# A fused hybrid encoder layer: another order of ScalarE's evictions around the query, key and value projections, and queries normed on GpSimd

## The chip, the cores and the metric

The kernel runs on 1 core of one Trainium2 chip. The metric is the device time of one execution in microseconds; before the change it is 776.61 us, the median of three runs (775.46 to 776.95).

## The reference

One encoder layer over 512 tokens of width 1024: a Hyena long convolution beside a grouped-query attention, a cross attention to 256 memory tokens, and a two-level mixture of 16 experts. All data are fp32. The part that matters here is the grouped-query attention (8 query heads, 2 key heads of 64 columns; `q`, `k`, `v` and the convolution's input `u_hy` are columns of one projection `h @ w_in`):

```python
q = rope_2d(rms_norm(q.reshape(B, L, N_Q_HEADS, HEAD_DIM), q_norm), row, col)
k = rope_2d(rms_norm(k.reshape(B, L, N_KV_HEADS, HEAD_DIM), k_norm), row, col)
...
s = jnp.einsum('bkgqd,bksd->bkgqs', qblk, kt).astype(jnp.float32) * scale
p = jax.nn.softmax(s, axis=-1).astype(vt.dtype)
return jnp.einsum('bkgqs,bksd->bkgqd', p, vt)
```

The norm of a query is one number for each token and head. It scales a whole row of scores, so it may be applied to the query before the scores, or to the row of scores afterwards.

## The kernel before

Tokens lie on the 128 partitions in four tiles (`TT` = 4). Each fp32 matmul is done as three in a rounded format: an operand is split into a high part (a copy on ScalarE) and a low part (the rest), and high by high, high by low and low by high are added up in PSUM. There is no planner: the order of each engine's work is written out by hand, engines meet at semaphores, and each engine's queue is run in order.

**Weights.** They come in pieces of 512 KB, numbered over the whole kernel (`pieces`): 8 to 11 are `v` of the convolution, 12 to 15 its first gate `g1`, 16 to 19 the queries `q`, 20 and 21 the keys and values `kv`, 22 to 25 the second gate `g2`, 26 on the output projection. SyncE loads them in order into a ring of three buffers (`load_piece`, L540); piece 22 has a buffer of its own, `w_raw_extra`, and before its load SyncE waits until the last forward transform, `("fwd", 1, 1, 3)`, has been computed. The load of a piece waits until the piece before it in the same buffer has been used. ScalarE makes the high part (`weight_hi`, L792). The low part is made by VectorE (`weight_lo`, L1256), or, for the pieces in `ADDED` (16 to 25), thus: ScalarE writes the negated high part into `w_lo` (L795), and GpSimd issues a second load of the piece, which adds to it (`add_piece`, L651). TensorE waits for both parts (`wait_low`) and multiplies (`chunk_jobs`, L2158).

**The stage that is changed.** TensorE's order there is: forward transforms of the convolution's second order (L2096) with the pieces of `q` between them, then piece 19, `kv` (20, 21), three pieces of `g2` (22 to 24), the transposes of the first keys and queries (`kT`, `qT`, L2103), piece 25, and then 32 attention steps (one tile of 128 queries of one head each: scores `S`, transposed probabilities `PT`, output `O`). The results of `q` and of `kv` lie in the same four PSUM banks, 4 to 7, one for each tile of tokens, so a tile of `kv` waits until ScalarE has evicted that tile of `q` (a square, L911, and a copy, L912). The first results of `g2` lie in these banks too, and wait for the evictions of `kv` (L917, L918). ScalarE's own order there is: pieces 20 and 21, the second row of the last transform (`evac_second`, L779), piece 22, a root for the memory's keys (`head_rms`, L784, with an activation table to load), four tiles of `q`, pieces 23 and 24, four tiles of `kv`, piece 25, roots of the query and key norms.

**Queries.** VectorE rotates each tile (`roped`, L1540 to L1544), sums the squares (L1599 for the queries, L1568 for the keys), takes reciprocals of the roots, and norms and rotates the keys. The queries' inverse norms are not applied to the queries: `gqa_max` finds the row maximum (L1648) and multiplies it by the inverse norm (L1649), and `gqa_exp` (L978) has the inverse norm as its scale. ScalarE copies the high parts of queries and keys (L930, L939), VectorE subtracts for the low parts (L1573, L1611). Then VectorE does the second half of the convolution's last filter (`filtered(1, 1)`, from L1498), the outer taps of two tiles of `g2` (`outer_taps`, L1387, L1391), three maxima, and two tiles of taps more. GpSimd has little to do: after piece 25 it adds the two halves of an identity (L657), and squares each head's output (L663).

In the attention steps, bank 6 is for `O`, bank 7 for the convolution's transposes, and the others go round for `S` and `PT`. `HR_STEPS` says after which steps the normed convolution rows are transposed (`hr`); each is split by ScalarE and VectorE and must be done before the output projection's products at the end of the stage.

Of the kernel before, what the change touches and what calls it, by code (L numbers as in the profile page):

```python
# [9 lines left out]
ALU = mybir.AluOpType  # L10
ACT = mybir.ActivationFunctionType
AX = mybir.AxisListType
# [20 lines left out]
NB = 28  # L33
MAXB = 24
SPARE = T
ADDED = range(16, 26)
AHEAD = 2
MAHEAD = 3
NHI = 6
# [17 lines left out]
for _name, _n in (("gq", HD), ("gk", HD), ("gmq", MHD), ("gmk", MHD), ("b_router", NG + NE),  # L57
# [5 lines left out]

GATE_STEPS = [1, 2, 3, 4]
INV_STEPS = [5, 7, 8, 9]
HR_STEPS = [23, 25, 27, 28]
Y_SQUARE_STEP = 11
Y_ROOT_STEP = 17
Y_NORM_STEP = 19
# [6 lines left out]


STAGE_BANKS = {"filt": lambda o, t, way: 2 * t + way, "mv": lambda j: 4 + j, "l1row": lambda o: (7, 0)[o], "l1": lambda o: (6, 1)[o],
               "spec": lambda o, h, r: 4 + SPEC_ORDER.index(r), "fwd": lambda o, h, r: r, "u": lambda c: (c % 4, 4 + c % 4)[c >= 4],
               "q": lambda i: 4 + i, "kv": lambda i: 4 + i, "zT": lambda r: r, "gT": lambda o, r: 2 + r % 2,  # L80
               "inv": lambda o, h, rp: 2 * h + rp, "kT": lambda j: 2 + j, "qT": lambda h: 2 + h}

# [66 lines left out]
def build(nc, a, out, xn_dram, y_dram):  # L151
    with ExitStack() as ctx:
# [141 lines left out]
        last_s = max(n for n, j in enumerate(jobs) if j[0] == "PT")  # L294
        for n, j in enumerate(jobs):
            if n == first_s:
                turn = 0
            if j[0] == "O":
                b = 6
            elif first_s < n < tail_s and j[0] in ("OT", "hr", "gT", "inv"):  # L300
                number[j] = len(number)
                b = 7
            elif j[0] in STAGE_BANKS and not first_s < n < tail_s:
                number[j] = len(number)
                b, turn = STAGE_BANKS[j[0]](*j[1:]), 4
            elif j[0] == "gates":
                number[j] = len(number)
                b = 7
            elif j[0] == "mk":
                number[j] = len(number)  # L310
                b = 6 + j[1]
            elif j[:2] == ("hT", 0):
                number[j] = len(number)
                b, turn = j[2] % 6, 0
            elif j[0] == "yT":
                number[j] = len(number)
                b = (6, 7, after[4], after[5])[j[1]]
            elif j[:2] == ("wout", 0):
                number[j] = len(number)
                b = after[j[2]]  # L320
                turn = b + 1
            else:
                number[j] = len(number)
                span = 6 if first_s <= n <= last_s else 8
                b, turn = turn % span, (turn + 1) % span
            place[j] = (b, uses[b])
            uses[b] += 1
            if n == last_s:
                after = [(turn + c) % 6 for c in range(6)]
# [48 lines left out]
        s_hrms = sem("head_rms_ready")  # L378
        s_abs = sem("filt_abs_ready")
        s_rope = sem("rope_ready")  # L380
        s_qhi = sem("q_hi_ready")
        s_qlo = sem("q_lo_ready")
        s_khi = sem("k_hi_ready")
# [117 lines left out]
        def wait_slot(eng, n):  # L501

            if n == extra_piece:
                eng.wait_ge(s_ab, 2)
                wait_filled(eng, ("fwd", 1, 1, 3))
            elif ring_turn(n) > 1:
                wait_used(eng, max(m for m in range(n) if ring(m) == ring(n)))

# [128 lines left out]
        def _(pool):  # L637
# [9 lines left out]
            pool.memset(a2[FF:P, 0:1], 0.0).then_inc(s_w3, 1)  # L647

            def add_piece(n):
                pool.wait_ge(s_wn, n - ADDED[0] + 1)  # L650
                pool.dma_start(piece_view(w_lo, n), pieces[n][3], accum_op=ALU.add).then_inc(added_ld[ring(n)], 16)  # L651

            for n in ADDED:
                add_piece(n)

            pool.wait_ge(s_ab, 4)
            pool.tensor_tensor(ident_pair[:], ident[:, 0:HD], ident[:, HD:P], ALU.add).then_inc(s_pair, 1)  # L657
# [77 lines left out]
        def _(act):  # L735
# [51 lines left out]
            def weight_hi(lo, n):  # L787

                for m in range(lo, lo + n):
                    act.wait_ge(ring_ld[ring(m)], 16 * ring_turn(m))  # L790
                    wait_slot(act, m)
                    act.activation(w_hi[ring(m)][:], w_raw[ring(m)][:], ACT.Copy).then_inc(s_wh, 1)  # L792
                    if m in ADDED:
                        act.wait_ge(s_wh, m + 1)
                        act.activation(w_lo[ring(m)][:], w_hi[ring(m)][:].bitcast(F32), ACT.Copy, scale=-1.0).then_inc(s_wn, 1)  # L795
# [89 lines left out]
            evac_second(("spec", 1, 0))  # L885
            weight_hi(12, 1)
            centre_tap(0)
            evac_second(("spec", 1, 1))
            weight_hi(13, 1)
            evac_z()  # L890
# [10 lines left out]
            z_half_hi(0)  # L901
            z_half_hi(1)
            evac_second(("fwd", 1, 0))
            weight_hi(20, 2)
            evac_second(("fwd", 1, 1))
            weight_hi(22, 1)
            head_rms(40, MT * MH, MHD, 1)
            for i in range(TT):
                job = ("q", i)
                wait_filled(act, job)  # L910
                act.activation(q_sq[:, i, :], bank(job)[:], ACT.Square).then_inc(s_qsq, 1)  # L911
                free(act.activation(qkv[:, i, 0:512], bank(job)[:], ACT.Copy), job)  # L912
            weight_hi(23, 2)
            for i in range(TT):
                job = ("kv", i)
                wait_filled(act, job)
                act.activation(k_sq[:, i, :], bank(job)[:, 0:NKV * HD], ACT.Square).then_inc(s_qsq, 1)  # L917
                free(act.activation(qkv[:, i, 512:768], bank(job)[:, 0:256], ACT.Copy), job)  # L918
            weight_hi(25, 1)
            head_rms(240, TT * NQ, HD, 2)  # L920
            head_rms(230, TT * NKV, HD, 3)
# [2 lines left out]
            act.activation(v_split[:, :, :, 0, :], qkv[:, :, 640:768].rearrange("p i (g d) -> p i g d", d=HD), ACT.Copy)\  # L924
                .then_inc(s_vhi, 1)

            def q_split_hi(i, roped_count):

                act.wait_ge(s_rope, roped_count)
                act.activation(q_split[:, i, :, 0, :], qkv[:, i, 0:512].rearrange("p (h d) -> p h d", d=HD), ACT.Copy)\  # L930
                    .then_inc(s_qhi, 1)

            q_split_hi(0, 1)
            q_split_hi(1, 2)
            q_split_hi(2, 3)
            q_split_hi(3, 4)
            act.wait_ge(s_rope, 5)
            for w in (0, 2):
                ins = act.activation(k_split[:, :, :, w, :], qkv[:, :, 512:640].rearrange("p i (g d) -> p i g d", d=HD), ACT.Copy)  # L939
# [33 lines left out]
            def gqa_exp(s):  # L973
                act.wait_ge(s_max, s + 1)
                if s >= NPR:
                    wait_filled(act, ("PT", s - NPR))
                c0 = column(s)
                free(act.activation(pr[:, s % NPR, :], bank(("S", s))[:], ACT.Exp, bias=small[:, 100 + c0:101 + c0],  # L978
                                    scale=small[:, 240 + c0:241 + c0],
                                    accum_out=small[:, 140 + c0:141 + c0]), ("S", s))  # L980

            def gqa_pt_hi(s):
# [243 lines left out]
        def _(dve):  # L1226
# [364 lines left out]
            filtered(1, 0, made)  # L1591
            spectrum(1, 1)
            last = multiplied(1, 1)
            for i in range(TT):
                wait_freed(dve, ("q", i))
            for i in range(TT - 1):
# [47 lines left out]
            def gqa_max(s):  # L1644
                wait_filled(dve, ("S", s))
                c0 = column(s)
                top = small[:, 100 + c0:101 + c0]
                link(dve.tensor_reduce(top, bank(("S", s))[:], AX.X, ALU.max, negate=True))  # L1648
                dve.tensor_tensor(top, top, small[:, 240 + c0:241 + c0], ALU.mult).then_inc(s_max, 1)  # L1649

            def gqa_lo(s):

# [1105 lines left out]
```

## Time and profile before

| | |
|---|---|
| runs | 775.46, 776.95, 776.61 us; median 776.61 us |
| the profiled execution | 778.07 us, of which the core's span is 776.2 us |
| mean granted TensorE clock | 0.971 |
| TensorE matmuls busy | 721.1 us (93%) |
| VectorE, ScalarE, GpSimd busy | 603.6 us (78%), 474.8 us (61%), 88.5 us (11%) |

Times in rows are from the start of the span. A row of the timeline names start, duration, engine, line, operation and tiles; in brackets stands how long the engine had been idle, and what ended that. A row of the chain is a piece of the work that, followed back from the last instruction, set the end. SPq and POOLq are the sequencers of SyncE and GpSimd.

### The profile page before, as it was taken

What the parts mean: (1) busy time and instruction counts of PE and PEld (TensorE: products, weight loads), DVE (VectorE), ACT (ScalarE), POOL (GpSimd) and SP (SyncE); (2) the same over time, 40 slices, a digit from 0 to 9 for tenths busy, and PEclk for the clock granted to TensorE, in tenths of its full rate; (3) what the DMA queues carried; (4) which work ended last, traced back from release to release, by engine and by line L of the source; (5) the groups of instructions that cost most, each with busy time, mean ns of one, the idle gap of its engine ahead of it and who ended that gap; (6) DMA issues with size and microseconds to landing.
All of it is one profiled execution on the core that took longest, in us unless ns stands there. A gap on an engine that the chain in (4) does not pass through costs nothing.

```text
span 776.2 us, 10776 instructions
## 1 busy us (share of the span) xinstructions
PE 721.1 (93%) x3602; PEld 598.2 (77%) x3602; DVE 603.6 (78%) x900; ACT 474.8 (61%) x703; POOL 88.5 (11%) x104
## 2 busy tenths in 40 slices
PE   4899999998899877989999999999999999999993
PEld 2666888887688766878786887888888888888872
DVE  5779669999776777454485678899989999999881
ACT  5954131546547787331675442888888888777782
POOL 0000000111100000000000002023222322222101
PEclk8999999999999999999999988999999999999997
DMA  8661111746620300023121875999999999999741
GB/s 290 182 135 47 55 54 50 144 106 137 135 82 1 109 2 1 28 81 109 55 83 61 326 297 193 419 362 377 384 365 373 374 384 372 373 369 383 292 155 22
DMA packets 34038, 150.66 MB, mean 194 GB/s; under 512 B 6063, under 2 KB 9903, under 8 KB 27856
## 3 DMA queue, kind: packets, MB, share of 16 engines
q1 hardware_dynamic: 25584, 134.42, 47.3%
q0 software_dynamic: 8416, 15.74, 9.4%
q8 instruction: 23, 0.38, 0.2%
q14 instruction: 15, 0.12, 0.0%
HBM read 145.94 MB, written 12.58 MB: 204 GB/s over the span
## 4 chain that ended last, share of the span: by engine, by line
PE 77%; DVE 8%; ACT 7%; DMA 4%; issue 2%; SPq 0%; POOL 0%; DVEq 0%; ACTq 0%; POOLq 0%
PE bank L2158 20%; PE bank L2577 11%; PE bank L2579 11%; PE bank L2578 11%; PE bank L2096 10%; PE bank L2103 3%; DMA slot<-in_w_down 2%; PE bank L2572 2%; PE bank L2171 1%; PE bank L2516 1%; ACT pr L1086 1%; PE bank L2491 1%; PE bank L2489 1%; PE bank L2490 1%; DMA w_raw<-in_w_in 1%
## 5 line engine op out<-in xcount | busy, mean ns | idle before, releaser
L2009 DVE TENSOR_TENSOR e_lo<-slot,e_hi 128x1024 fp32r<-128x1024 f32 x192 | 221.4, 1217 | 10.9 <-ACT e_hi L1136 10.9
L1136 ACT ACTIVATE e_hi<-slot 128x1024 fp32r<-128x1024 f32 x192 | 188.3, 1060 | 10.9 <-DMA slot<-in_w_down 6.3
L2577 PE MATMUL bank<-e_hi,hgT_hi 128*128 128x512 f32 x240 | 95.0, 396 | 0.3 <-DVE hgT_lo L2021 0.3
L2579 PE MATMUL bank<-e_hi,hgT_lo 128*128 128x512 f32 x240 | 93.6, 390 | 0.0
L2578 PE MATMUL bank<-e_lo,hgT_hi 128*128 128x512 f32 x240 | 93.4, 389 | 0.0
L792 ACT ACTIVATE w_hi<-w_raw 128x1024 fp32r<-128x1024 f32 x40 | 41.8, 1058 | 82.9 <-DMA w_raw<-in_w_in 52.8
L1256 DVE TENSOR_TENSOR w_lo<-w_raw,w_hi 128x1024 fp32r<-128x1024 f32 x31 | 37.6, 1221 | 32.8 <-ACT w_hi L792 32.6
L2577 PEld LDWEIGHTS bank<-e_hi,hgT_hi 128*128 128x128 f32 x240 | 45.2, 188 | 9.6 <-DVE hgT_lo L2021 0.7
L2579 PEld LDWEIGHTS bank<-e_hi,hgT_lo 128*128 128x128 f32 x240 | 45.0, 188 | 9.6
L2578 PEld LDWEIGHTS bank<-e_lo,hgT_hi 128*128 128x128 f32 x240 | 45.1, 188 | 8.8
L2577 PE MATMUL bank<-e_hi,gaT_hi 128*128 128x512 f32 x120 | 48.1, 401 | 0.0
L2579 PE MATMUL bank<-e_hi,gaT_lo 128*128 128x512 f32 x120 | 46.9, 391 | 0.0
L2578 PE MATMUL bank<-e_lo,gaT_hi 128*128 128x512 f32 x120 | 46.8, 390 | 0.0
L2158 PE MATMUL bank<-w_hi,hT_hi 128*128 128x512 f32 (+1 forms) x96 | 34.5, 359 | 4.0 <-ACT qkv L912 3.2
L2158 PE MATMUL bank<-hT_hi,w_hi 128*128 128x512 f32 x88 | 34.7, 395 | 0.0
L2103 PE MATMUL bank<-ident,pr 128*128 128x128 f32 x160 | 25.9, 286 | 9.2 <-ACT pr L978 7.8
L703 POOL DMA_INDIRECT out_dram<-eo,meta_i x16 | 25.6, 1597 | 77.3 <-ACT eo L1171 47.0
L2158 PE MATMUL bank<-hT_hi,w_lo 128*128 128x512 f32 x88 | 34.3, 390 | 0.0
L2158 PE MATMUL bank<-hT_lo,w_hi 128*128 128x512 f32 x88 | 34.3, 389 | 0.0
L2158 PE MATMUL bank<-w_hi,hT_lo 128*128 128x512 f32 (+1 forms) x96 | 34.0, 354 | 0.0
L2158 PE MATMUL bank<-w_lo,hT_hi 128*128 128x512 f32 (+1 forms) x96 | 34.0, 354 | 0.0
L1154 ACT ACTIVATE hgT_hi<-bank 128x512 fp32r<-128x512 f32 x28 | 15.2, 595 | 29.1 <-PE bank L2572 29.1
(431 smaller groups left out, 1705.1 us busy)
## 6 DMA issues: line engine op xcount, KB each, us to landing
slot<-in_w_down SPq DMA_DIRECT2D x16, 2048.0 KB, 17.0
slot<-in_w_gate SPq DMA_DIRECT2D x16, 2048.0 KB, 15.5
slot<-in_w_up SPq DMA_DIRECT2D x16, 2048.0 KB, 16.7
w_raw<-in_w_in SPq DMA_DIRECT2D x17, 512.0 KB, 3.6
w_lo<-in_w_in POOLq DMA_DIRECT2D x9, 512.0 KB, 5.9
w_raw<-in_w_out SPq DMA_DIRECT2D x8, 512.0 KB, 3.7
w_raw<-in_w_k_mem SPq DMA_DIRECT2D x4, 512.0 KB, 6.5
x_in<-in_x SPq DMA_DIRECT2D x4, 512.0 KB, 9.4
```

Source lines behind the costliest of these rows:

```text
L703: pool.indirect_dma_start(out[0], bass.IndirectOffsetOnAxis(ap=meta_i[:, q, 0:1], axis=0), eo[q][:], None, bounds_check=T - 1, oob_is_err= ...
L792: act.activation(w_hi[ring(m)][:], w_raw[ring(m)][:], ACT.Copy).then_inc(s_wh, 1)
L1136: act.activation(e_hi[buffer(b, j)][:], slot[slot_][:, 1024 * part:1024 * (part + 1)], ACT.Copy).then_inc(s_ehi, 1)
L1256: dve.tensor_tensor(w_lo[slot_][:], w_raw[slot_][:], w_hi[slot_][:].bitcast(F32), ALU.subtract)\
L2009: dve.tensor_tensor(e_lo[slot_][:, at_], slot[slot_][:, at_], e_hi[buffer(b, j)][:].bitcast(F32), ALU.subtract)\
L2096: ins = pe.matmul(dst, l, r, start=(n == 0), stop=(n == len(pairs) - 1))
L2103: ins = pe.transpose(bank(job)[:, n * width:(n + 1) * width], s, ident[:])
L2158: ins = pe.matmul(bank(job)[:, 0:width], left, right, start=(k == 0 and m == 0), stop=(final and m == 2))
L2572: ins = pe.transpose(banks[half][:, k * P:(k + 1) * P], hg[q][:, c:D:KT], ident[:])
L2577: pe.matmul(dst, act_hi, w_hi_, start=first, stop=False)
L2578: pe.matmul(dst, act_hi, w_lo_, start=False, stop=False)
L2579: return pe.matmul(dst, act_lo, w_hi_, start=False, stop=last)
```

## The change

Four things move or change:

- ScalarE's order: the root for the memory's keys goes to an early place, behind the first taps of the convolution; the last transform's second row is evicted ahead of piece 20; the tiles of `q` are evicted two by two, with piece 21 between them; then pieces 22 and 23, two tiles of `kv`, piece 24, two tiles of `kv`, piece 25.
- Piece 22: SyncE's load no longer waits for the last transform, ScalarE's copy does. The piece leaves `ADDED`; VectorE makes its low part before it rotates the queries.
- GpSimd multiplies each rotated tile of queries (128 x 512) by the inverse norms, in place; ScalarE's high parts of the queries wait for that. `gqa_max` loses its multiplication, `gqa_exp` its scale.
- PSUM and steps: `g2`'s results go to banks 0, 1, 6 and 7, the first queries' transposes to 4 and 5, the attention's banks start at 2, and the last `hr` goes from step 28 to 29.

```diff
-ADDED = range(16, 26)
+ADDED = (16, 17, 18, 19, 20, 21, 23, 24, 25)
...
-HR_STEPS = [23, 25, 27, 28]
+HR_STEPS = [23, 25, 27, 29]
...
-"u": lambda c: (c % 4, 4 + c % 4)[c >= 4],
+"u": lambda c: (0, 1, 2, 3, 4, 5, 6, 7, 0, 1, 6, 7)[c],
...
-"qT": lambda h: 2 + h}
+"qT": lambda h: 4 + h}
...
             if n == first_s:
-                turn = 0
+                turn = 2
...
             if n == extra_piece:
                 eng.wait_ge(s_ab, 2)
-                wait_filled(eng, ("fwd", 1, 1, 3))
...
             for n in ADDED:
                 add_piece(n)
+
+            pool.wait_ge(s_qinv, 1)
+            for i in range(TT):
+                pool.wait_ge(s_rope, i + 1)
+                x3 = qkv[:, i, 0:512].rearrange("p (h d) -> p h d", d=HD)
+                by = small[:, 240 + NQ * i:240 + NQ * (i + 1)].unsqueeze(2).to_broadcast([P, NQ, HD])
+                pool.tensor_tensor(x3, x3, by, ALU.mult).then_inc(s_scaled, 1)
...
                     wait_slot(act, m)
+                    if m == extra_piece:
+                        wait_filled(act, ("fwd", 1, 1, 3))
...
             centre_tap(0)
+            head_rms(40, MT * MH, MHD, 1)
             evac_second(("spec", 1, 1))
...
             evac_second(("fwd", 1, 0))
-            weight_hi(20, 2)
             evac_second(("fwd", 1, 1))
-            weight_hi(22, 1)
-            head_rms(40, MT * MH, MHD, 1)
-            for i in range(TT):
+            weight_hi(20, 1)
...
+            q_evac(0)
+            q_evac(1)
+            weight_hi(21, 1)
+            q_evac(2)
+            q_evac(3)
+            weight_hi(22, 2)
+            kv_evac(0)
+            kv_evac(1)
+            weight_hi(24, 1)
+            kv_evac(2)
+            kv_evac(3)
             weight_hi(25, 1)
...
-                act.wait_ge(s_rope, roped_count)
+                act.wait_ge(s_scaled, i + 1)
...
-                                    scale=small[:, 240 + c0:241 + c0],
...
             last = multiplied(1, 1)
+            weight_lo(22, 1)
...
-                link(dve.tensor_reduce(top, bank(("S", s))[:], AX.X, ALU.max, negate=True))
-                dve.tensor_tensor(top, top, small[:, 240 + c0:241 + c0], ALU.mult).then_inc(s_max, 1)
+                dve.tensor_reduce(top, bank(("S", s))[:], AX.X, ALU.max, negate=True).then_inc(s_max, 1)
```

## Rows read from the trace of the kernel before

**Rows 1.** The page's chain that ended last, shares of the span by engine.
```profile
PE 77%; DVE 8%; ACT 7%; DMA 4%; issue 2%; SPq 0%; POOL 0%; DVEq 0%; ACTq 0%; POOLq 0%
```

**Rows 2.** The chain in order of time: start us, us, what.
```profile
178.45 3.62 DMA w_raw_extra<-in_w_in
...
184.27 1.28 ACT L784
...
186.98 6.00 PE bank L2158 x48
193.00 6.63 DMA w_raw<-in_w_in
199.66 1.07 ACT w_hi L792
...
202.39 18.17 PE bank L2158 x72
...
258.52 0.77 ACT pr L978 x2
```

**Rows 3.** TensorE's waits, 140 to 240 us: us in total, times, longest.
```profile
PE bank L2158 <- ACT qkv L918: 3.7, 1, 3.7
PE bank L2158 <- ACT qkv L912: 3.2, 1, 3.2
```

**Rows 4.** Two stretches: busy time of each engine, then TensorE's granted clock, DMA share, GB/s.
```profile
187.00:198.80 11.80, 11.73 (x96) 11.52 (x96) 11.49 (x16) 4.77 (x8) 1.19 (x1) 1.00 0.70 133
...
202.40:210.00 7.60, 7.60 (x27) 6.15 (x28) 5.96 (x14) 7.54 (x17) 2.09 (x2) 0.78 0.73 111
```

**Rows 5.** ScalarE's timeline, 185 to 230 us.
```profile
185.77 0.58 ACT L911 ACTIVATE q_sq<-bank 128x512 f32<-128x512 f32 x1
...
207.95 2.18 ACT L930 ACTIVATE q_split<-qkv 128x512 fp32r<-128x512 f32 x4
210.20 1.15 ACT L939 ACTIVATE k_split<-qkv 128x512 fp32r<-128x512 f32 x2
...
229.79 0.78 ACT L978 ACTIVATE pr<-bank,small 128x512 f32<-128x512 f32 x1 [0.66 <-DVE small L1649]
```

**Rows 6.** Issue to landing: SyncE's pieces (100-240 us), GpSimd's added pieces, piece 22's.
```profile
DMA to landing us min/median/max: 3.4/3.7/6.6
...
DMA to landing us min/median/max: 5.7/5.9/7.4
...
DMA to landing us min/median/max: 7.0/7.0/7.0
```

**Rows 7.** VectorE's timeline, 190 to 230 us.
```profile
190.57 0.75 DVE L1540 TENSOR_TENSOR rope_tmp<-qkv,rope_q 128x256 f32<-128x256 f32 x2
...
197.31 2.29 DVE L1599 TENSOR_REDUCE small<-q_sq 128x32 f32<-128x2048 f32 x1
203.80 0.69 DVE L1568 TENSOR_REDUCE small<-k_sq 128x8 f32<-128x512 f32 x1 [4.21 <-ACT qkv L918]
...
213.82 1.22 DVE L1498 TENSOR_TENSOR second_level<-first_level 128x1024 f32<-128x1024 f32 x1
...
225.14 0.75 DVE L1387 SCALAR_TENSOR_TENSOR u<-bank,cols,u 128x511 f32<-128x511 f32 x1 [3.83 <-ACT u L807]
...
228.87 0.69 DVE L1648 TENSOR_REDUCE small<-bank 128x1 f32<-128x512 f32 x1 [0.24 <-PE bank L2096]
229.59 0.16 DVE L1649 TENSOR_TENSOR small<-small 128x1 f32<-128x1 f32 x1
```

**Rows 8.** GpSimd's elementwise operations: L657 (timeline, its sequencer), L663 (duration ns).
```profile
221.39 0.31 POOL L657 TENSOR_TENSOR ident_pair<-ident 128x64 f32<-128x64 f32 x1 [14.30 <-DVE inv_in L1353]
...
L657 POOLq MODIFY_POOL_CONFIG  x2: 496/496/496, 206.6 to 206.7; - x2
...
L663 POOL TENSOR_TENSOR o_sq<-att x8: 613/614/736, 252.2 to 327.9; 128x256 f32<-128x256 f32 x8
```

**Rows 9.** A wait of TensorE, 300 to 331 us: us in total, times, longest.
```profile
PE bank L2103 <- DVE yT_lo L1641: 2.6, 1, 2.6
```

More of the change, by code:

```diff
@@ L78 @@
 STAGE_BANKS = {"filt": lambda o, t, way: 2 * t + way, "mv": lambda j: 4 + j, "l1row": lambda o: (7, 0)[o], "l1": lambda o: (6, 1)[o],
-               "spec": lambda o, h, r: 4 + SPEC_ORDER.index(r), "fwd": lambda o, h, r: r, "u": lambda c: (c % 4, 4 + c % 4)[c >= 4],
+               "spec": lambda o, h, r: 4 + SPEC_ORDER.index(r), "fwd": lambda o, h, r: r, "u": lambda c: (0, 1, 2, 3, 4, 5, 6, 7, 0, 1, 6, 7)[c],
                "q": lambda i: 4 + i, "kv": lambda i: 4 + i, "zT": lambda r: r, "gT": lambda o, r: 2 + r % 2,
-               "inv": lambda o, h, rp: 2 * h + rp, "kT": lambda j: 2 + j, "qT": lambda h: 2 + h}
+               "inv": lambda o, h, rp: 2 * h + rp, "kT": lambda j: 2 + j, "qT": lambda h: 4 + h}
 def psum_jobs():
@@ L380, in build @@
         s_rope = sem("rope_ready")
+        s_scaled = sem("q_rows_normed")
         s_qhi = sem("q_hi_ready")
@@ L649, in add_piece @@
             def add_piece(n):
-                pool.wait_ge(s_wn, n - ADDED[0] + 1)
+                pool.wait_ge(s_wn, ADDED.index(n) + 1)
                 pool.dma_start(piece_view(w_lo, n), pieces[n][3], accum_op=ALU.add).then_inc(added_ld[ring(n)], 16)
@@ L903, in _, with q_evac @@
             evac_second(("fwd", 1, 0))
-            weight_hi(20, 2)
             evac_second(("fwd", 1, 1))
-            weight_hi(22, 1)
-            head_rms(40, MT * MH, MHD, 1)
-            for i in range(TT):
+            weight_hi(20, 1)
+            def q_evac(i):
                 job = ("q", i)
@@ L912, in _, with kv_evac @@
                 free(act.activation(qkv[:, i, 0:512], bank(job)[:], ACT.Copy), job)
-            weight_hi(23, 2)
-            for i in range(TT):
+            def kv_evac(i):
                 job = ("kv", i)
@@ L925, in _, with q_split_hi @@
                 .then_inc(s_vhi, 1)
-            def q_split_hi(i, roped_count):
-                act.wait_ge(s_rope, roped_count)
+            def q_split_hi(i):
+                act.wait_ge(s_scaled, i + 1)
                 act.activation(q_split[:, i, :, 0, :], qkv[:, i, 0:512].rearrange("p (h d) -> p h d", d=HD), ACT.Copy)\
                     .then_inc(s_qhi, 1)
[L933 to L936, printed above, removed]
+            q_split_hi(0)
+            q_split_hi(1)
+            q_split_hi(2)
+            q_split_hi(3)
             act.wait_ge(s_rope, 5)
```

## The prediction

> **What bounds the kernel now.** I read the page's chain first. TensorE holds 77% of it [rows 1], so time is won where TensorE stands still, or where another engine's piece stands in the chain. The chain in order of time shows such a place between 178 and 232 us [rows 2]: the load of piece 22, ScalarE's table load at 184.27, `kv` on TensorE from 186.98, the load of piece 24 at 193.00, its copy at 199.66, and `g2` from 202.39. TensorE's waits say the same from its side: between 140 and 240 us only two are long, 3.2 us until ScalarE has copied the first tile of `q`, and 3.7 us until it has copied `kv` [rows 3]. In both ScalarE could have evicted earlier: what it stood at was a weight copy whose load had not landed. The windows add a third loss: after the second wait the granted clock was 0.78 for 7.6 us, so 1.7 us of it went to the lower of the two levels (1.2 GHz); after the first, of 3.2 us, it was 1.00 [rows 4].
>
> **The change, part by part.** I lay out the new order with durations of the old one.
>
> *Queries.* TensorE ends the last transform at 178.4 (the load that waits for it starts at 178.45 [rows 2]) and piece 19 at 183.8 (186.98 less 3.15), 1.36 us for each tile of tokens. ScalarE now evicts the transform's second row at about 175 and then copies piece 20, a pair of copies at 1.07 [rows 2]; GpSimd issues the added load at 177.8, and it lands after 5.9 us [rows 6], at 183.7. That is 8 us later than before and just in time; I count 0.2 us of waiting. The tiles of `q` are full at 179.7, 181.1, 182.4 and 183.8; a square and a copy at 0.48 spacing (0.58 long [rows 5]) free the first two by 182.2. Then comes the pair for piece 21, to 184.4; its added load is issued at 184.6 and takes 5.7 to 7.4 us. I take 7.0, which piece 22's took from 184.5 beside the same load of piece 23 [rows 6]: 191.6. The first `kv` piece takes 5.9 us (half of 11.8 [rows 4]) from 184.0 to 189.9. So a new wait of 1.7 us (0.4 to 2.1) replaces the old one of 3.2, and `kv` ends at 197.5 instead of 198.8. SyncE's load of piece 22 starts at 174.5, behind piece 21's; nothing queued behind it moves, since piece 23 waits for the end of `q` at 183.8 as before.
>
> *`g2`.* Its first two results go to banks that are free, the other two need tiles 2 and 3 of `kv`. ScalarE copies piece 24 ahead of these: load at 189.9, 6.6 us as before [rows 2], 196.5, the pair to 198.7, the tiles to 199.6. TensorE wants the third bank at 200.2, so the second wait goes, and with it the fall of the clock: 18.2 us [rows 2] become 16.5, from 197.5 to 214.0 instead of 220.6. Piece 22's low part costs VectorE 1.2 us at 190.6, where `roped` began [rows 7], and saves ScalarE a copy.
>
> *Norms.* VectorE: three tiles rotated in 6.75 us (190.57 to 197.31), the sum 2.29, key sums 0.6, the last tile 2.25 [rows 7]; from 191.8 on that ends at 203.6, and the old wait of 4.2 us for `kv` at 203.80 goes. Piece 25 is loaded from 197.6 in 3.7 us [rows 6], its pair of copies ends at 203.5, the roots at 204.0, the reciprocals at 204.4, against 207.0 before. Thus ScalarE's roots end last here, by 0.4 us.
>
> *The multiplications.* GpSimd stands behind the issue of piece 25's added load, to 205.0, and a step that the trace shows at its first `TENSOR_TENSOR`, `MODIFY_POOL_CONFIG`, 0.5 us [rows 8]: it starts at 205.5. No row has its 128x512 operation. From the two shapes that are there, 64 columns in 0.31 and 256 in 0.61 us, a line gives 1.0; twice the 0.61 gives 1.2; twice the slowest, 0.74, gives 1.5 [rows 8]. I take 1.23, from the nearest row; at the rate of the 64 columns, the far end, it would be 2.5. Four end at 210.4. Behind them in line are ScalarE's last query copy (2.18/4 us) and, on its queue, the two key copies (1.15 [rows 5]), to 212.1; then VectorE's last four subtractions, 2.4 us, to 214.5. The filter's second half, which follows, started at 213.82 before, so up to here the multiplications take back all that VectorE had won. But it ran for 7.5 us and then waited 3.83 us for `g2` at 225.14 [rows 7]; now it ends at 222.0, and `g2`'s last piece, from 216.0 on TensorE, is there already. Four taps at 0.7 end at 224.8, and the first maximum starts there and not at 228.87: **4.1 us** (4.9 at 1.0 us a multiplication, 3.1 at 1.5, minus 1 at 2.5). TensorE has the scores at 222.2, so VectorE ends last.
>
> *Attention.* Each maximum loses its 0.16 us multiplication [rows 7]; pieces of four of them stand in the chain before 235 us, where VectorE is behind: **0.7 us**. Later the chain holds some four more and eight or nine exponentials (as at 258.52 [rows 2]). An exponential with two pointer operands takes 0.78 us, a copy with none 0.58 [rows 5]; dropping one is worth 0 to 0.2, I take 0.1. That makes 1.5 us, of which I count half, **0.8 us**, since TensorE's own products take over as the bound between them (bounds 0 and 1.5).
>
> *At nothing.* The memory keys' root moves with its 1.28 us table load to 106 us, ahead of a wait of ScalarE for transposes; without that cover it costs 1.3. The last `hr` at step 29: TensorE waited 2.6 us for the one before it [rows 9], but the probabilities of the last step wait for ScalarE at about the same time; between a gain of 2.6 and a loss of one split, about 1.2. The banks' new places are free when they are opened; a missed one would cost up to the 0.7 us of an eviction.
>
> **Sum.** 4.1 + 0.7 + 0.8 = 5.6 us. The profiled execution took 778.07 us and would take 772.5; it stands 1.5 us over the median. From the median of 776.61 that is **771.0 us**.
>
> **Rivals.**
>
> *GpSimd's first operation is late (slower side).* The configuration step stands before the first `TENSOR_TENSOR` and has no other reason to be there. Before, it ran at 206.6, and the operation started at 221.39, as soon as VectorE released it; so up to 14.2 us of code loading could have lain hidden in the 14.3 us of idling [rows 8]. Now the step sits in the path: issued at about 204.8, with four multiplications, all high parts and VectorE's whole queue behind it. Against it: the sequencer's record is 0.5 us long, and no row shows a load. Every microsecond over 0.5 goes to the end; from about 6 us on the change gains nothing. At the middle of the bound, 7.3 us, it is 771.0 + 6.8 = 777.8 us; at its end 784.7.
>
> The Trainium skill (GPSIMD Engine Reference, 2.1 Instruction dispatch) says that a first call to freshly loaded code pays some 6 us which no instruction of the profile shows. By that rule the sum would be 771.0 + 5.5 = 776.5 us, no change. No run here shows it yet; the trace of before allows it.
>
> *The added loads stay late.* Pieces 20 and 21 now have no slack. If piece 21 takes 7.4 us and piece 25's load 6.6, as the slowest did [rows 6], the roots come 0.4 + 2.9 us later: 774.3 us. For it speaks that three transfers overlap near 190 us, against it that piece 25's load meets the quiet part of the next added one.
>
> *The attention gives more.* VectorE loses some 0.2 us in each of 32 steps, ScalarE perhaps 0.1. If the second half of the 1.5 us and the 2.6 us at `hr` also come through, it is 767.7 us. Against it: most of the chain there is TensorE's.
>
> **How the numbers follow.** A measurement of this kernel tells about 0.2% (1.6 us) from no change. The forecast has 0.47, and by the spread of the multiplication and half of the attention's bounds its own range is 769 to 774 us. The late first operation has 0.30: 0.07 faster, 0.13 the same, 0.10 slower. Late loads have 0.10: 0.07 faster, 0.03 the same. More from the attention has 0.13. Faster 0.74, same 0.16, slower 0.10. The range, 766.8 to 777.8, leaves out the worse half of the first rival and a little at the low end.
>
> **What would show it.** In the changed trace: `kv` on TensorE from about 184.0 with a gap of 0.4 to 2.1 us in its middle; no wait between `kv` and `g2`, and a clock of 1.00 there; reciprocals near 204.4; GpSimd's first multiplication at 205.5 and each 1.0 to 1.5 us long; the filter's second half near 214.5 with no idling after it; the first maximum at 224.8. If the first multiplication starts several microseconds after reciprocals and the issue of piece 25, the first rival holds. If `kv` ends after 198.8, the order of evictions was not worth its name. If the first maximum is right and the end is not, my reading of the attention was wrong.

## The result, and the profile of the changed kernel

The changed kernel took 772.05 us (median of 5, 770.95 to 773.24), the kernel before beside it 776.16 (5, 774.43 to 776.95): a ratio of 0.9944, 95% interval 0.9923 to 0.9965. That is 4.1 us less; 5.6 were forecast. A second measurement (r1 below) gave 772.0 against 776.06, 0.9952 (0.9932 to 0.9971). The execution profiled below took 770.95 us, the fastest of its five, with a span of 769.1. That of before, 778.07 us, lies above its median, so the two spans are 7.1 us apart, 3 more than the medians.

TensorE's waits between 140 and 240 us in the changed kernel (us in total, times, longest). The two of [rows 3] are gone. In their place stand a wait for piece 21's added load, and one for the first probabilities:

```profile
PE bank L2123 <- ACT pr L999: 3.6, 1, 3.6
PE bank L2178 <- DMA w_lo<-in_w_in: 2.3, 1, 2.3
```

Its granted clock (the number before the DMA share), to be held against [rows 4]:

```profile
190.00:197.00 7.00, 4.72 (x27) 0.76 0.80 166
197.00:214.00 17.00, 17.00 (x89) 1.00 0.59 126
192.40:200.00 7.60, 7.50 (x49) 0.78 0.52 110
```

The old fall of the clock, in `g2`, is gone as forecast. But the new wait had one of its own: 0.78 for the 7.6 us of `kv`'s second piece.

The chain in order of time (start us, us, what), where [rows 2] had its loads and copies:

```profile
184.94 7.51 DMA w_lo<-in_w_in
...
192.50 7.53 PE bank L2178 x48
200.04 4.16 DMA w_raw<-in_w_in
...
204.22 1.07 ACT w_hi L801
205.31 1.06 ACT w_lo L804
206.38 0.41 ACT small L791 x2
...
206.88 0.35 DVE small L1626
...
208.05 4.31 DVE rope_tmp L1579 x4
```

So the first maximum hangs on piece 21's load, on `kv`, on piece 25 (whose load waits for `kv` to end) and on ScalarE's roots, which stand behind its copies. The last line is a surprise: four small operations of the keys' rotation, 4.3 us. VectorE's timeline has them too (start, duration, engine, line, operation, output and inputs, idle time before):

```profile
203.12 0.69 DVE L1564 TENSOR_TENSOR qkv<-qkv,rope_tmp 128x512 f32<-128x512 f32 x1
206.88 0.35 DVE L1626 RECIPROCAL small<-small 128x32 f32<-128x32 f32 x1 [3.07 <-ACT small L791]
...
207.33 0.69 DVE L1576 TENSOR_TENSOR qkv<-qkv,small 128x512 f32<-128x512 f32 x1
208.05 4.30 DVE L1579 TENSOR_TENSOR rope_tmp<-qkv,rope 128x128 f32<-128x128 f32 x4
...
217.46 1.22 DVE L1518 TENSOR_TENSOR second_level<-first_level 128x1024 f32<-128x1024 f32 x1
...
227.62 1.88 DVE L1669 TENSOR_REDUCE small<-bank 128x1 f32<-128x512 f32 x3
```

and beside them GpSimd's, with a view of line 661 (its sequencer's step among it), for [rows 8]:

```profile
206.68 1.19 POOL L651 DMA_DIRECT2D w_lo<-in_w_in  x1 [5.43 <-ACT w_lo L804]
208.01 4.19 POOL L661 TENSOR_TENSOR qkv<-qkv,small 128x512 f32<-128x512 f32 x4
```

```profile
L661 POOL TENSOR_TENSOR qkv<-qkv,small x4: 1037/1084/1090, 208.0 to 211.1; 128x512 f32<-128x512 f32 x4
L661 POOLq MODIFY_POOL_CONFIG  x2: 502/502/502, 207.4 to 207.4; - x2
```

The configuration step starts at 207.4 and takes 0.50 us, while the record of the issue runs from 206.68 to 207.87; the first multiplication starts at 208.01. VectorE's four operations start at 208.05, 209.12, 210.17 and 211.22, each just behind the start of a multiplication (208.01, 209.02, 210.06, 211.12) and each some 1.13 us long. In the kernel before all four took 0.90 us; its reciprocals and its four operations:

```profile
206.64 0.35 DVE L1605 RECIPROCAL small<-small 128x32 f32<-128x32 f32 x1
...
207.82 0.90 DVE L1559 TENSOR_TENSOR rope_tmp<-qkv,rope 128x128 f32<-128x128 f32 x4
```

The later part of the stage, by the 32 maxima (view of their line: duration in ns, first and last start), the first nine and all; the kernel before, then the changed one:

```profile
L1648 DVE TENSOR_REDUCE small<-bank x9: 680/685/692, 228.9 to 243.7; 128x1 f32<-128x512 f32 x9
L1648 DVE TENSOR_REDUCE small<-bank x32: 669/683/693, 228.9 to 306.6; 128x1 f32<-128x512 f32 x32
```

```profile
L1669 DVE TENSOR_REDUCE small<-bank x9: 675/681/691, 227.6 to 241.6; 128x1 f32<-128x512 f32 x9
L1669 DVE TENSOR_REDUCE small<-bank x32: 668/681/692, 227.6 to 302.6; 128x1 f32<-128x512 f32 x32
```

**Where the 7.1 us between the two traces lie.** The first maximum starts at 227.62 instead of 228.87 [rows 7]: 1.25. From it to the ninth 14.01 instead of 14.81 us pass: 0.8. From the ninth to the 32nd, 61.02 instead of 62.96: 1.9. From there to the last copy of `att`, 19.4 instead of 21.1: 1.7. The rest is 447.1 instead of 448.4 us long, 1.35, of the size by which this part differs among the traces below (446.4 to 448.8).

### The profile page after: what moved, and what is told of

Read it like the earlier page. It is cut to its first block, busy times and chain, and to the rows that moved or that the text cites. A ratio compares the mean times of both kernels' runs of the same rounds, so it can differ in the third digit from the quotient of the medians.

```text
span 769.1 us, 10747 instructions
## 1 busy us (share of the span) xinstructions
PE 714.6 (93%) x3602; PEld 593.9 (77%) x3602; DVE 602.4 (78%) x869; ACT 470.8 (61%) x702; POOL 92.0 (12%) x107
## 4 chain that ended last, share of the span: by engine, by line
PE 74%; DVE 12%; ACT 7%; DMA 4%; issue 2%; SPq 0%; POOL 0%; DVEq 0%; POOLq 0%; ACTq 0%
PE bank L2178 18%; PE bank L2597 11%; PE bank L2599 11%; PE bank L2598 11%; PE bank L2116 9%; PE bank L2123 3%; DMA slot<-in_w_down 2%; PE bank L2592 2%; PE bank L2191 1%; ACT pr L1106 1%; DMA w_lo<-in_w_in 1%; PE bank L2511 1%; PE bank L2510 1%; PE bank L2509 1%; PE bank L2634 1%
## 5 line engine op out<-in xcount | busy, mean ns | idle before, releaser
L651 POOL DMA_DIRECT2D w_lo<-in_w_in x9 | 11.1, 1235 | 195.9 <-ACT w_lo L804 195.9
L2123 PEld LDWEIGHTS bank<-ident,pr 128*128 128x128 f32 x160 | 18.7, 142 | 20.3 <-ACT pr L999 15.8
```

The lines of the kernel that those rows point to most:

```text
L2123: ins = pe.transpose(bank(job)[:, n * width:(n + 1) * width], s, ident[:])
```

## The experiments

The starts that the comparisons use, worked out from each trace (us); the last three columns are lengths: reciprocals to first maximum, first to ninth, ninth to 32nd. "Old" is the norming of before: scale in the exponential, second operation at each maximum.

```
kernel                       norming  reciprocals  1st max.  between  1st-9th  9th-32nd
before                       old        206.64      228.87    22.23    14.81    62.96
changed                      GpSimd     206.88      227.62    20.74    14.01    61.02
e1 order only                old        207.32      225.00    17.68    14.80    61.37
e2 norms only                GpSimd     208.94      229.67    20.74    14.02    60.93
e3 VectorE multiplies        VectorE    203.62      223.50    19.88    15.06    60.94
e4 piece 21 first            GpSimd     204.18      224.83    20.65    14.02    61.91
e5 joined                    VectorE    203.18      223.06    19.88    15.07    60.03
e6 row step back             GpSimd     204.60      225.33    20.73    15.05    60.03
e7 keys after mult.          GpSimd     204.72      226.90    22.17    15.05    60.02
e8 joined, old norming       old        203.85      221.85    18.00    15.35    62.26
r1 changed again             GpSimd     205.47      226.21    20.74    15.04    60.02
r2 e8 again                  old        203.16      221.16    18.00    15.31    62.97
r3 e5 again                  VectorE    203.65      223.52    19.88    16.03    60.03
```

**The two halves apart (e1, e2).** e1 is the changed kernel with the old norming. e2 is the kernel before with the new one.

```diff
 # e1, taken out of the changed kernel
...
-                pool.tensor_tensor(x3, x3, by, ALU.mult).then_inc(s_scaled, 1)
...
+                                    scale=small[:, 240 + c0:241 + c0],
...
+                dve.tensor_tensor(top, top, small[:, 240 + c0:241 + c0], ALU.mult).then_inc(s_max, 1)
```

> The changed kernel with the old way of norming: no multiplications on GpSimd, inverse norms applied in the maximum and as the exponential's scale. The order of evictions, the banks and the step of the last transposes stay new. Theory: in the changed kernel GpSimd's four multiplications hold up VectorE's four 128x128 rotation operations of the keys, which took 4.30 us there and 0.90 us before; without them these take 0.9 us again, the first maximum comes at about 224.2 us instead of 227.6, and the attention steps go as before; time 771 to 772.5 us, as fast as the whole change. Rival: the order gives next to nothing and the gain is that of the lighter attention steps; then the time is 775 us or more. The Trainium skill (SBUF - State Buffer, Who interferes with whom) says that a VectorE instruction with two SBUF inputs and a GpSimd instruction that reads SBUF exclude each other for a whole instruction; by it 0.9 us would return.

Measured: 770.23 us, 0.9944 (0.9922 to 0.9967) of before, 0.8 below the range expected:

```profile
208.50 0.90 DVE L1572 TENSOR_TENSOR rope_tmp<-qkv,rope 128x128 f32<-128x128 f32 x4
```

The four operations took 0.90 us. From the reciprocals to the first maximum 17.68 us passed instead of 20.74, so the multiplications with all that hangs on them cost 3.06 us there. The reciprocals came late (207.32), and with them the first maximum, at 225.00 and not at 224.2. The time is that of the whole change: in the new order the norming wins nothing that these runs can tell.

> The kernel before with only the new way of norming: GpSimd multiplies, no scale in the exponential, no second operation in the maximum; the order of evictions, the banks and the steps stay old. Theory: VectorE's four rotation operations of the keys are held up here too (4.3 us), but VectorE waited 3.8 us for the second gate's results at 225 us in any case, so the first maximum stays at 228.9 us, and the gain is that of the attention steps alone, 1.5 to 3.7 us: 772.5 to 774.7 us. Rival: all of the gain comes from the order of evictions; then the time is 776 us or more.

Measured: 773.06 us, 0.9976 (0.9955 to 0.9997), in the range expected. The four operations take 4.3 us in the old order as well:

```profile
208.94 0.35 DVE L1612 RECIPROCAL small<-small 128x32 f32<-128x32 f32 x1 [1.65 <-ACT small L792]
...
210.11 4.29 DVE L1566 TENSOR_TENSOR rope_tmp<-qkv,rope 128x128 f32<-128x128 f32 x4
...
229.67 1.88 DVE L1655 TENSOR_REDUCE small<-bank 128x1 f32<-128x512 f32 x3
```

Yet the first maximum is only 0.8 us later than before, though the reciprocals are 2.3 later. (TensorE's first wait, 3.2 us as before, was followed here by a fall of the clock, which it was not in the trace of before [rows 4].)

```profile
190.00:197.00 7.00, 7.00 (x46) 0.72 0.48 78
```

In the old order VectorE idled 3.83 us for `g2` further on [rows 7], and that wait takes up the cost. In the new order `g2` is early and the cost is paid in full. So the traces give a reason why the halves need not add up. The times alone, 4.3 us (1 - 0.9944) and 1.9 us (1 - 0.9976) apart and 4.3 together, don't show it: their intervals, some 1.7 us to either side, would also allow a plain sum.

**Who multiplies (e3).** The multiplications on VectorE, ahead of the keys' rotation:

```diff
-                pool.tensor_tensor(x3, x3, by, ALU.mult).then_inc(s_scaled, 1)
...
 # in VectorE's stream, ahead of keys_roped()
+                dve.tensor_tensor(x3, x3, by, ALU.mult).then_inc(s_scaled, 1)
```

> The changed kernel, with the four multiplications on VectorE, ahead of the keys' rotation, instead of GpSimd. Theory (GpSimd and VectorE exclude each other): the four 128x128 operations take 0.9 us together, the four multiplications about 2.6, so from the reciprocals to the first low part of the queries it is 5.8 us instead of 6.9; the first maximum comes at about 226.8 instead of 227.6, the time is some 0.8 us below the changed kernel's, 771.3 us. Rival (the rotation is slow for another reason, as its operands or its place): the four still take 4.3 us, the multiplications come on top, and the time is 774 us.

Measured: 770.25 us, 0.9944 (0.9925 to 0.9962), 1.05 below what was expected and the same ratio as the changed kernel's. VectorE's timeline:

```profile
203.62 0.35 DVE L1619 RECIPROCAL small<-small 128x32 f32<-128x32 f32 x1 [0.22 <-ACT small L784]
...
204.08 2.50 DVE L1625 TENSOR_TENSOR qkv<-qkv,small 128x512 f32<-128x512 f32 x4
...
207.34 0.90 DVE L1572 TENSOR_TENSOR rope_tmp<-qkv,rope 128x128 f32<-128x128 f32 x4
```

The four are back at 0.90. The first maximum came at 223.50, 3.3 earlier than expected, because the reciprocals were early: TensorE's wait for piece 21 was 1.2 us here and the clock stayed at 1.00. Only the stretch from the reciprocals on compares the two engines. VectorE multiplies in 2.5 us what takes GpSimd 4.2, and 19.88 us pass up to the first maximum: 0.86 less than with GpSimd, 2.2 more than with the old norming. So in this stretch the work was given to the other engine at a loss, though VectorE is the one in the chain.

**What slows the four operations (e7).** VectorE waits for GpSimd's fourth multiplication before it begins with the keys:

```diff
+            dve.wait_ge(s_scaled, TT)
             keys_roped()
```

> The changed kernel, in which VectorE begins the keys' norming and rotation only when GpSimd has ended its four multiplications. Theory (a VectorE operation with two inputs and a GpSimd operation shut each other out): the four rotation operations take 0.90 us instead of 4.30, the one ahead of them 0.69, and a GpSimd multiplication is recorded at 0.8 to 1.0 us instead of 1.04 to 1.09, since part of that was waiting; so the first maximum comes at 227 to 228.5, hardly later than the changed kernel's 227.62, though VectorE idles for some 4 us: 771 to 773 us. Rival (the four operations are slowed by something else, such as the queries' rows being read at the same time or their shape in this place): they stay near 4.3, the first maximum comes at 231 to 232, 775 us.

Measured: 773.63 us, 0.9973 (0.9955 to 0.9991), 0.6 above the range expected. GpSimd, then VectorE:

```profile
205.85 4.05 POOL L661 TENSOR_TENSOR qkv<-qkv,small 128x512 f32<-128x512 f32 x4
```

```profile
210.01 0.69 DVE L1576 TENSOR_TENSOR qkv<-qkv,small 128x512 f32<-128x512 f32 x1 [4.87 <-POOL qkv L661]
210.74 0.90 DVE L1579 TENSOR_TENSOR rope_tmp<-qkv,rope 128x128 f32<-128x128 f32 x4
```

The same operations in the same place take 0.90 us, so neither their shape nor what they read slowed them: they had stood behind GpSimd. ScalarE's copies of the queries, which ran beside them too, are not the cause either: in the kernel before the four ran beside the same copies (207.95 [rows 5]) in 0.90 us. Each multiplication now takes 1.035 us instead of 1.085, so GpSimd hardly lost anything by the meeting; I had expected it to lose more. The first maximum, 226.90, lies just outside the range expected, 227 to 228.5. Counted from the reciprocals, the full wait costs 1.4 us more (22.17 against 20.74) than letting the two alternate.

The Trainium skill (SBUF — State Buffer, "Who interferes with whom") says that a VectorE instruction with both inputs in SBUF (the memory of the tiles) shuts out, and is shut out by, a GpSimd instruction that reads SBUF, for the whole of an instruction. This case agrees: 0.90 us apart, 4.30 together, in turns of one instruction each.

**The wait for piece 21 (e4).** Piece 21 copied right behind piece 20, ahead of the tiles of `q`:

```diff
-            weight_hi(20, 1)
+            weight_hi(20, 2)
...
             q_evac(1)
-            weight_hi(21, 1)
             q_evac(2)
```

> The changed kernel, but ScalarE copies piece 21 before it evicts the queries, right behind piece 20. Theory: TensorE's new wait of 2.3 us in the middle of the keys and values goes, and with it the fall of the clock to 0.76; keys and values end at about 197.7 us instead of 200.0, piece 25 is loaded that much earlier, the reciprocals come at 204.5, the first maximum at about 225.3 us, the time is 769 to 770 us. Rival: VectorE's chain sets the first maximum whatever TensorE does; then the wait goes and the time stays at 772 us.

Measured: 770.0 us, 0.9938 (0.9914 to 0.9962). TensorE's wait for the load is gone (its longest waits from 140 to 215 us are 0.4 and 0.3), the clock from 190 to 197 us is 1.00, the reciprocals start at 204.18 with no idling before them, and the first maximum at 224.83: 2.8 us earlier than in the changed kernel's trace.

```profile
190.00:197.00 7.00, 7.00 (x57) 1.00 0.64 136
```

```profile
204.63 1.57 DVE L1575 TENSOR_TENSOR qkv<-qkv,small 128x512 f32<-128x512 f32 x1
206.24 3.32 DVE L1578 TENSOR_TENSOR rope_tmp<-qkv,rope 128x128 f32<-128x128 f32 x4
```

```profile
L661 POOL TENSOR_TENSOR qkv<-qkv,small x4: 1036/1090/1482, 204.6 to 208.1; 128x512 f32<-128x512 f32 x4
```

The four operations still took 3.3 us and the one before them 1.57. So wait and clock delayed the first maximum, and the exclusion comes on top. Here GpSimd lost too: beside VectorE's 128x512 operation (0.69 us alone) one multiplication took 1.48 us. In e6 below, where TensorE waits but the clock stays up, the first maximum comes at 225.33, only 0.5 later than here. The times can't tell this kernel (0.9938) from the changed one (0.9944); against the rival stands the trace.

**The last rows' step (e6).**

```diff
-HR_STEPS = [23, 25, 27, 29]
+HR_STEPS = [23, 25, 27, 28]
```

> The changed kernel with the last set of recurrent rows at step 28 again, all else the same. Theory (the wait for its low part was on the path): TensorE's wait on yT_lo is 2 to 2.6 us again (0.4 to 0.6 in the changed kernel), the first maximum stays at 227 to 228, and from there to the last attention copy 1 to 2 us more pass than the changed kernel's 94.4, or at least 97.5: 772.5 to 773.5 us. Rival (the probabilities wait for ScalarE instead, as the forecast had it): the wait comes back and the stretch does not grow, 771 to 772 us.

Measured: 771.0 us, 0.9938 (0.9914 to 0.9961). The wait of [rows 9] is back; TensorE's waits in e6, and in e7, which has step 29:

```profile
PE bank L2123 <- DVE yT_lo L1662: 2.6, 1, 2.6
PE bank L2123 <- ACT pr L999: 1.5, 1, 1.5
```

```profile
PE bank L2124 <- ACT pr L999: 3.9, 2, 2.4
```

It ends at 305.2, after the 32nd maximum (300.41). From there to the end of the last copy of `att` 21.1 us pass, against 21.0 in e7, both at a mean clock of 0.92. So the rival holds, as the prediction had it: the 2.6 us take the place of a wait of 2.4 for the probabilities. From the first maximum to that end it is 96.2 us, 1.8 more than the changed kernel's 94.4, which is what the theory expected; but e7 has 96.0 with step 29, so the 1.8 go with the clock and not with the step.

This execution also shows the changed order up to the first maximum with another clock. TensorE waited 1.9 us for piece 21, and then (the clock, and the second piece of `kv` in the chain):

```profile
190.00:197.00 7.00, 5.09 (x42) 1.00 0.85 170
```

```profile
191.91 6.03 PE bank L2178 x48
```

With the clock at 1.00 the piece takes 6.03 us and not 7.53, the reciprocals start at 204.60 and the first maximum at 225.33, against 206.88 and 227.62 where the clock was 0.76. The instructions up to there are the same; the load landed 0.6 us earlier here.

**Joined (e5, e8), and the three side by side (r1 to r3).** e5 joins e3 and e4 and puts ScalarE's roots ahead of piece 25; e8 is that order with the old norming.

```diff
-            weight_hi(25, 1)
             head_rms(240, TT * NQ, HD, 2)
             head_rms(230, TT * NKV, HD, 3)
+            weight_hi(25, 1)
```

> The changed kernel with three edits joined: piece 21's copies with piece 20's, the multiplications on VectorE, and ScalarE's two roots ahead of its copies of piece 25. Theory (VectorE sets the first maximum once no load does, and shares nothing with GpSimd): no TensorE wait for piece 21, reciprocals at 203.6 to 204.2, the four rotation operations 0.90 us, first maximum at 223.3 to 224.0, that is no earlier than with the multiplications on VectorE alone (223.50), since the same operations stand in line there; 769 to 770.5 us. Rival (the gains of the three edits add up): first maximum at 222 or earlier, 768 us.

Measured: 770.01 us, 0.9931 (0.9913 to 0.9949), reciprocals at 203.18 and first maximum at 223.06, 0.4 and 0.2 ahead of the ranges expected. The gains don't add up to 222 or less: from its last rotation of the queries to the first maximum VectorE's line of operations has no gap left to close.

> The new order with the old norming of the queries (scale in the exponential, second operation at each maximum), piece 21's copies with piece 20's, and the two roots ahead of piece 25's copies. Theory (the multiplications cost more ahead of the attention than they give in it; without them VectorE's line is 2.5 to 3.4 us shorter): reciprocals at 203.6 to 204.3, first maximum at 222 to 223, where TensorE's scores become the bound; 768.5 to 770 us. Rival (norming the queries ahead is worth more in the attention): 771 us or more, slower than with all three edits joined.

Measured: 769.58 us, 0.9925 (0.9906 to 0.9944), first maximum at 221.85, 0.15 ahead of the range expected. VectorE did not wait for TensorE's scores there, so they had not become the bound. The kernel is no slower than e5, so the rival falls: from the reciprocals to the first maximum it wins 1.9 us over VectorE's multiplications, and loses about as much in the attention.

> The changed kernel once more, as it is. Theory (whether the clock falls after the 2 us wait for piece 21 varies from execution to execution of the same instructions): reciprocals at 204.4 to 205 and first maximum at 225 to 225.6 where the clock stays at 1.00 between 190 and 197 us, 206.9 and 227.6 where it falls to about 0.76; 771 to 772 us, ratio 0.9935 to 0.995.

Measured: 772.0 us, 0.9952 (0.9932 to 0.9971). The wait was 2.0 us, the clock fell, and the reciprocals came at 205.47, the first maximum at 226.21, between my two cases: the load of piece 21 had landed 1.2 us earlier than in the first trace.

```profile
190.00:197.00 7.00, 5.70 (x35) 0.76 0.70 151
```

> The new order with piece 21 and the roots earlier and the old norming of the queries, once more beside the changed kernel on one chip. Theory (GpSimd's multiplications cost about 3 us ahead of the attention and give about 1 in it): 1.5 to 2 us below the changed kernel's median, first maximum at 221.9. Rival (the norming gives in the attention what it costs ahead of it): within 0.5 us of the changed kernel.

Measured: 769.49 us, 0.9915 (0.9890 to 0.9939), 2.5 below the changed kernel beside it, more than expected; first maximum at 221.16. By the ratios it is 0.9963 of the changed kernel, with 0.0031 either way, so the rival (within 0.5 us) is unlikely, but only just outside.

> The three edits joined with the multiplications on VectorE, once more beside the two others. Theory: between the two, 0.5 to 1.5 us below the changed kernel's median, first maximum at 223.1.

Measured: 768.15 us, 0.9908 (0.9880 to 0.9937), 3.9 below the changed kernel and not between the two; first maximum at 223.52, 0.4 later than expected. Over both measurements each, e5 (0.9931, 0.9908) and e8 (0.9925, 0.9915) can't be told apart. Both lie below the changed kernel in each (0.9944, 0.9952); for r3 the quotient is 0.9908/0.9952 = 0.9956, with 0.0035 either way if the two half-widths (0.0028, 0.0020) add as independent errors. So e5's version beats the kernel before by 5.4 and 7.1 us in the two measurements (0.69% and 0.92%). It beats the changed one by 3.4 us in the second, side by side; in the first, 0.9931 against 0.9944, the two can't be told apart.

## Why the prediction was right, and by which steps not

**Right: the mechanism. The 5.6 us come out only where the clock stays up, and in no single execution.** The two old waits went, `g2` came early at a clock of 1.00, and VectorE set the first maximum. In e6 and e7 the new wait was 1.9 and 2.2 us (forecast 1.7, 0.4 to 2.1), and the reciprocals ended at 204.95 and 205.07. (The forecast's 204.4 is their end, as its 207.0 for the kernel before shows: 206.64 and 0.35 us.) e6's first maximum came at 225.33 (forecast 224.8): 3.5 us earlier than before, where 4.1 were forecast. The attention gives 2.1 at a clock of 1.00, where 1.5 were forecast. Together that is 5.6, put together from stretches of several traces: e6's own clock was 0.89 from its first to its ninth maximum. That the sum meets the forecast is luck, since the one term is 0.6 too large and the other 0.6 too small. e1 shows that the order alone gives the whole gain; what its single parts (banks, piece 22, the moved root) give was not measured apart.

**Failed: "a new wait of 1.7 us (0.4 to 2.1) replaces the old one of 3.2, and `kv` ends at 197.5".** The forecast counted the fall of the clock that goes with the old wait for `kv` and gave the new wait none. In three of the six traces with this order up to 200 us the clock fell after it (waits of 2.3, 2.4 and 2.0 us: changed, e1, r1), in three it didn't (1.9, 2.2 and, in e3, 1.2). In the changed kernel's trace `kv` ended at 200.0, later than before (198.8), and by the prediction's own sign "the order of evictions was not worth its name". Of the 2.5 us by which it was late, 0.9 is the load (192.5 instead of 191.6) and 1.5 the clock (7.53 us for the second piece, 6.03 in e6). The order's worth was in what follows: `g2` without a wait and at 1.00. The reciprocals ended 2.8 us late, and the first maximum gained 1.25 us and not 4.1. This step holds the miss. Taking the falls in, the gain is 1.25 (changed) or 2.7 (r1) at the first maximum and 1.6 to 2.1 in the attention, 2.9 to 4.8; the medians gave 4.1. That this lies well inside the range is owed in part to the attention's 0.6 us more.

**Right in its number, with a term missing: 20.4 us from the reciprocals' end to the first maximum.** 20.39 were measured (227.62 less 207.23). The forecast had GpSimd's own time in the path (1.23 us each; 1.04 to 1.09 measured), and ScalarE's copies behind it, with VectorE waiting for them after an unhindered rotation. In truth VectorE lost 3.4 us to the exclusion and then found the copies ready. The loss fell mostly into a wait that I had counted anyway, so that the number came out is partly luck. e7 shows that without the meeting the stretch is no shorter, only because there VectorE has to wait for GpSimd first; the exclusion with everything else kept can't be had in a run, and what it cost by itself stays open.

**Right: the attention's 0.7 us.** First to ninth maximum: 14.81 and 14.80 with the old norming, 14.01 and 14.02 with the new one, 0.8 us. All four are at a mean clock of 1.00. (Where it was 0.89 in this stretch, the new norming takes 15.04 to 15.07, in e3, e5, e6, e7 and r1, and the old 15.31 and 15.35, in r2 and e8, so there the gain is 0.3; r3, at 0.79, has 16.03.) **Mis-sized: the later 0.8 us**, half of 1.5. From the ninth to the 32nd maximum, at a clock of 1.00, it is 61.37 (e1) against 60.03 (e6): 1.3 us, in the views of both lines. At a mean clock of 0.97 it is 62.26 (e8) against 60.94 (e3), at 0.95 and 0.94 it is 62.96 (before) against 61.91 (e4): 1.3 and 1.05.

```profile
L1662 DVE TENSOR_REDUCE small<-bank x9: 679/683/692, 225.0 to 239.8; 128x1 f32<-128x512 f32 x9
L1662 DVE TENSOR_REDUCE small<-bank x32: 669/683/693, 225.0 to 301.2; 128x1 f32<-128x512 f32 x32
```

```profile
L1669 DVE TENSOR_REDUCE small<-bank x9: 682/691/692, 225.3 to 240.4; 128x1 f32<-128x512 f32 x9
L1669 DVE TENSOR_REDUCE small<-bank x32: 668/682/692, 225.3 to 300.4; 128x1 f32<-128x512 f32 x32
```

An exponential now takes 0.69 us and not 0.78 [rows 5]: 0.09, where I took 0.1.

**Refuted: GpSimd's late first operation.** The step took 0.5 us and the multiplication began 0.1 us later. The 6 us that the Trainium skill (GPSIMD Engine Reference, 2.1 Instruction dispatch) charges a first call to freshly loaded code did not appear in any run here: from the end of the issue's record (206.68 and 1.19 us) to the multiplication 0.14 us pass, in e7 as well. Whether this operation's code was freshly loaded, no row shows. **The late loads** came true in small: piece 21's load landed in 7.5 us where 7.0 were taken (6.4 to 7.9 in the six traces), piece 25's in 4.2 where 3.7 were. **At nothing** held for the memory keys' root: its table load at 106.5 us went into a wait of ScalarE for transposes, which shrank from 3.18 to 1.83 us. The last `hr` at step 29 gave at most 0.2 us (21.0 in e7 against 21.1 in e6).

**Not the change: the last 1.7 us before the end of the attention.** TensorE from 305 to 322 us, the changed kernel and then e6, whose program there has one set of rows at another step:

```profile
305.00:322.00 17.00, 14.73 (x85) 1.00 0.10 31
```

```profile
305.00:322.00 17.00, 16.80 (x87) 0.90 0.09 31
```

From the 32nd maximum to the last copy of `att` 19.4 us pass in the first and 21.1 in the second. The changed kernel's second trace has 19.4, e7's 21.0, before's 21.1: it goes with the clock of the execution. This and the 1.35 us of the rest, which no run explains, add up to the 3 us by which the two traces differ more than the medians; but the other stretches hold falls of the clock as well (from the ninth to the 32nd maximum the mean clock is 0.95 before and 0.97 in the changed kernel), so this is not shown to be where the 3 us come from.

## What to carry to other kernels

Work given to an idle engine isn't free for the busy one: look whether both then work at the same moment (here GpSimd's multiplications beside VectorE's operations with two inputs), and compare with what the busy engine would need itself (here 2.5 us against 4.2, and 3.4 of standing still). Where a long wait of TensorE is replaced by a short one, price the clock's fall with the short one too, at both outcomes. What an edit costs shows only once the wait that hid it is gone: in the old order the first maximum came 0.8 us later with the new norming, and that with reciprocals 2.3 us later; in the new order the norming cost 3.1 us there.

## What the hardware showed that I had not expected

VectorE and GpSimd took turns, one instruction each: operations of 0.29 us became 1.13 us long, about as long as the 1.085 us of GpSimd's, while GpSimd lost 0.05 us on each. A longer operation of VectorE's cost GpSimd more: 0.45 us in e4 (1.48 us beside one of 128x512).

The clock falls in spells, and which of them an execution gets is not fixed by its program: after waits of 2.3, 2.4 and 2.0 us it went to 0.76 or 0.77 (190 to 197 us), after 1.9 and 2.2 (and 1.2) it stayed at 1.00. In the old order the same 3.2 us wait left it at 1.00 in the trace of before and was followed by 0.72 in e2. From the ninth to the 32nd maximum a mean clock of 0.97 costs 0.9 us (60.93 to 61.02 against 60.03), 0.94 costs 1.9 (61.91); 0.92 in the last stretch costs 1.7. Single executions of one kernel differ by as much as this change is worth (769.31 to 774.88 us in the second measurement of the changed kernel), so only stretches at the same clock can be compared.
